# Token batches of 32 in the gate-logit, pool and recurrence projections of a hybrid decoder layer

## The diff under test

The logits, the pool projection and the recurrence projection are computed in the layout of the output product: for each weight tile and each batch of 32 tokens, four matmuls of 256 columns go to the partitions of the four column groups. Batch b of the logits and of yb lies in columns 256b to 256b+255 of the same bank as before; ya has one bank for each batch. The order of the last part follows the batches: of the last two ya tiles, batch 0 is multiplied ahead of batch 1; VectorE forms the pool and the recurrent half of batch 0, and the transposing sums of batch 0 (two squares from thb, two from tha) are interleaved with what is left of ya for batch 1. The last transposing sum of batch 1 (tha) is placed inside the output product of batch 0, after its fourth tile. The squares of one batch are 256 columns; the copies to SBUF are 128 columns on ScalarE, 128 and 256 columns on VectorE. `OUT_ORDER` changes with the new numbering of the chunks.

```diff
--- before.py
+++ after.py
@@ -100,7 +100,8 @@
 
 DIAGS = 4
 
-OUT_ORDER = (0, 1, 4, 5, 2, 3, 6, 7)
+OUT_ORDER = (0, 2, 4, 6, 1, 3, 5, 7)
+YA_LATE = 2
 
 
 def logits(fill):
@@ -319,6 +320,7 @@
             sem(s) for s in ("pooled_ready", "xp_ready", "poolt_done", "poolt_ready", "mixt_done", "mixt_ready"))
         thb_ready, mrg_ready, mgt_done, mgt_act, mgt_dve = (
             sem(s) for s in ("thb_ready", "mrg_ready", "mgt_done", "mgt_act", "mgt_dve"))
+        ya_done = sem("ya_done")
         pst_ready, pst_done, nvar_ready, nsd_ready, xn_ready, h1_ready = (
             sem(s) for s in ("pst_ready", "pst_done", "nvar_ready", "nsd_ready", "xn_ready", "h1_ready"))
         h1t_done, h1t_act, h1t_dve, q_done, q_ready, qt_done, qt_ready, s_ready = (
@@ -334,8 +336,8 @@
         X_BANK, RI_BANK = (0, 1), (2, 3, 4)
         TR_BANK = ((6, 7), (2, 3), (4, 5), (2, 3), (4, 5))
         GR_BANK, GELT_BANK, GLA_BANK, GLB_BANK = 7, (7, 5), 6, 7
-        XP_BANK, POOLT_BANK, MIXT_BANK, YB_BANK, YA_BANK, O_BANK = 5, 5, 5, 5, 4, (3, 2)
-        MGT_BANK, PST_BANK, H1T_BANK = (0, 1), (4, 6, 4, 4), ((0, 1), (0, 1))
+        XP_BANK, POOLT_BANK, MIXT_BANK, YB_BANK, YA_BANK, O_BANK = 5, 5, 5, 5, (4, 1), (3, 2)
+        MGT_BANK, PST_BANK, H1T_BANK = ((0, 6), (7, 7)), (4, 6, 4, 4), ((0, 1), (0, 1))
         Q_BANK, QT_BANK, S_BANK, F_BANK = (5, 5, 3, 3), (3, 3, 2, 2), (6, 4, 6, 0), (5, 3)
         COLS_BANK, LN_BANK, DUP_BANK, WARM_BANK = 7, 7, ((0, 1), (1, 7)), 2
         QUARTERS = HD // 2
@@ -479,9 +481,24 @@
             def own_rows(k):
                 return ht32[:, k, PW - OWN:PW]
 
+            def batch_tile(kind, k, b, out, stationary, start, stop):
+
+                tile = ring[:, ring_slot((kind, k)), :]
+                for g in range(GROUPS):
+                    last = mm(out[g * BATCH:(g + 1) * BATCH, :], stationary[:, b * BATCH:(b + 1) * BATCH],
+                              tile[:, g * GC:(g + 1) * GC], start=start, stop=stop)
+                return last
+
+            def batches_product(kind, k, bank, stationary, total):
+                pe.wait_ge(*ring_full((kind, k)))
+                for b in range(2):
+                    last = batch_tile(kind, k, b, ps[:, bank, b * GC:(b + 1) * GC], stationary,
+                                      k == 0 and b == 0, k == total - 1 and b == 1)
+                last.then_inc(used, 1)
+
             def logits_of(fill):
                 for kind, k in logits(fill):
-                    own_product(kind, range(k, k + 1), GLA_BANK if kind == "gla" else GLB_BANK, own_rows, C)
+                    batches_product(kind, k, GLA_BANK if kind == "gla" else GLB_BANK, own_rows(k), C)
 
             def row_transposes(t):
                 pe.wait_ge(h_ready, t + 1)
@@ -618,7 +635,8 @@
             gates_of(3)
             logits_of(5)
             pe.wait_ge(mixt_ready, POOL_GROUPS)
-            own_product("yb", range(POOL_GROUPS), YB_BANK, lambda g: mixt[:, g, :], POOL_GROUPS)
+            for g in range(POOL_GROUPS):
+                batches_product("yb", g, YB_BANK, mixt[:, g, :], POOL_GROUPS)
 
             pe.wait_ge(alpha_ready, 1)
             pe.wait_ge(ri_evac, 4 * C)
@@ -627,31 +645,43 @@
                     mm(ps[k // 2 * BATCH:(k // 2 + 1) * BATCH, O_BANK[b], k % 2 * P:(k % 2 + 1) * P],
                        own_rows(k)[:, b * BATCH:(b + 1) * BATCH], alpha_ident[:, :], start=k % 2 == 0, stop=False)
 
-            def merged_out(j):
-                return ps[:, MGT_BANK[j // 2], j % 2 * P:(j % 2 + 1) * P]
-
-            for c in range(C):
+            def merged(b, source, start):
+
+                for j in range(2):
+                    bank = MGT_BANK[b][j]
+                    first = start and (j == 0 or bank != MGT_BANK[b][0])
+                    last = mm(ps[:, bank, j * P:(j + 1) * P], source[:, b * GC + j * P:b * GC + (j + 1) * P],
+                              ident[:, :], start=first,
+                              stop=not start and (j == 1 or bank != MGT_BANK[b][1]))
+                return last
+
+            def ya_tile(c, b):
+                pe.wait_ge(*ring_full(("ya", c)))
+                return batch_tile("ya", c, b, ps[:, YA_BANK[b], 0:GC], yat[:, c, :], c == 0, c == C - 1)
+
+            for c in range(C - YA_LATE):
                 pe.wait_ge(ya_ready, c + 1)
-                own_product("ya", range(c, c + 1), YA_BANK, lambda k: yat[:, k, :], C)
+                ya_tile(c, 0)
+                ya_tile(c, 1).then_inc(used, 1)
+            for c in range(C - YA_LATE, C):
+                pe.wait_ge(ya_ready, c + 1)
+                last = ya_tile(c, 0)
+            last.then_inc(ya_done, 1)
             pe.wait_ge(thb_ready, 1)
-            for j in range(HD // P):
-                mm(merged_out(j), thb[:, j * P:(j + 1) * P], ident[:, :], start=j % 2 == 0, stop=False)
-            for b in range(2):
-                pe.wait_ge(mrg_ready, b + 1)
-                for j in (2 * b, 2 * b + 1):
-                    last = mm(merged_out(j), tha[:, j * P:(j + 1) * P], ident[:, :], start=False, stop=j % 2 == 1)
-                last.then_inc(mgt_done, 1)
-
-            def chunk_of(t):
-
-                def rows(k):
-                    at = (k % 4) * P + (k // 4) * OWN
-                    return t[:, at:at + OWN]
-                return rows
+            merged(0, thb, True)
+            ya_tile(C - 2, 1).then_inc(used, 1)
+            pe.wait_ge(mrg_ready, 1)
+            merged(0, tha, False).then_inc(mgt_done, 1)
+            ya_tile(C - 1, 1).then_inc(used, 1)
+            pe.wait_ge(thb_ready, 2)
+            merged(1, thb, True)
+
+            def merged_rows(b, k):
+                at = b * GC + k % 2 * P + k // 2 * BATCH
+                return mgt[:, at:at + BATCH]
 
             pe.wait_ge(mgt_act, 1)
             pe.wait_ge(wo_in, 16 * C)
-            merged_rows = chunk_of(mgt)
 
             def grouped(bank, stationary, moving, start, stop):
 
@@ -662,10 +692,13 @@
 
             def output_product(b, ks):
                 for k in ks:
-                    if b == 0 and k == 2:
+                    if b == 0 and k == 1:
+                        pe.wait_ge(mrg_ready, 2)
+                        merged(1, tha, False).then_inc(mgt_done, 1)
                         pe.wait_ge(mgt_dve, 1)
-                    last = grouped(O_BANK[b], merged_rows(k)[:, b * BATCH:(b + 1) * BATCH], wo[:, k, :], False,
-                                   k == OUT_ORDER[-1])
+                    if b == 1 and k == 0:
+                        pe.wait_ge(mgt_dve, 2)
+                    last = grouped(O_BANK[b], merged_rows(b, k), wo[:, k, :], False, k == OUT_ORDER[-1])
                 return last
 
             def collected(n):
@@ -1009,7 +1042,7 @@
             act.wait_ge(*multiplied("glb"))
             S_.activation(thb[:, :], ps[:, GLB_BANK, :], ACT.Tanh, scale=0.5).then_inc(th_ready, 1)
             act.wait_ge(mgt_done, 1)
-            S_.activation(mgt[:, 0:QUARTERS], ps[:, MGT_BANK[0], 0:QUARTERS], ACT.Copy, scale=0.5).then_inc(mgt_act, 1)
+            S_.activation(mgt[:, 0:P], ps[:, MGT_BANK[0][0], 0:P], ACT.Copy, scale=0.5).then_inc(mgt_act, 1)
 
             def deviation_of(n):
                 act.wait_ge(nvar_ready, n + 1)
@@ -1297,16 +1330,28 @@
                 recurrence(c)
 
 
+            def pool_half(b):
+                cols = slice(b * GC, (b + 1) * GC)
+                V.scalar_tensor_tensor(thb[:, cols], thb[:, cols], 1.0, ps[:, YB_BANK, cols], ALU.add, ALU.mult)\
+                    .then_inc(thb_ready, 1)
+
+            def recurrent_half(b):
+                cols = slice(b * GC, (b + 1) * GC)
+                V.scalar_tensor_tensor(tha[:, cols], tha[:, cols], 1.0, ps[:, YA_BANK[b], 0:GC], ALU.add, ALU.mult)\
+                    .then_inc(mrg_ready, 1)
+
             dve.wait_ge(th_ready, 2)
             dve.wait_ge(*multiplied("yb"))
-            V.scalar_tensor_tensor(thb[:, :], thb[:, :], 1.0, ps[:, YB_BANK, :], ALU.add, ALU.mult).then_inc(thb_ready, 1)
+            pool_half(0)
+            dve.wait_ge(ya_done, 1)
+            recurrent_half(0)
+            pool_half(1)
+            dve.wait_ge(mgt_done, 1)
+            V.tensor_scalar(mgt[:, P:2 * P], ps[:, MGT_BANK[0][1], P:2 * P], 0.5, None, ALU.mult).then_inc(mgt_dve, 1)
             dve.wait_ge(*multiplied("ya"))
-            for half in range(2):
-                cols = slice(half * QUARTERS, (half + 1) * QUARTERS)
-                V.scalar_tensor_tensor(tha[:, cols], tha[:, cols], 1.0, ps[:, YA_BANK, cols], ALU.add, ALU.mult)\
-                    .then_inc(mrg_ready, 1)
+            recurrent_half(1)
             dve.wait_ge(mgt_done, 2)
-            V.tensor_scalar(mgt[:, QUARTERS:], ps[:, MGT_BANK[1], 0:QUARTERS], 0.5, None, ALU.mult).then_inc(mgt_dve, 1)
+            V.tensor_scalar(mgt[:, GC:2 * GC], ps[:, MGT_BANK[1][0], 0:GC], 0.5, None, ALU.mult).then_inc(mgt_dve, 1)
 
             dve.wait_ge(const_in, 32)
             dve.wait_ge(cleared, 4)
```

## The program it belongs to

```python
h = layer_norm(concat([meta, x]), ln_in_g, ln_in_b)          # 528 x 1024
proj = h @ w_in                                              # xr, gate_r, xp, g_logits (2 x 1024)
y_a = rglru_branch(xr, gate_r, ...) @ w_proj_a               # conv, gates, scan over time, GeLU gate
y_b = pool_branch(xp, pool_w, pool_scale) @ w_proj_b         # 512 channels
gates = sigmoid(g_logits)
merged = gates[..., :D_MODEL] * y_a + gates[..., D_MODEL:] * y_b
h = layer_norm(ALPHA * h + merged @ w_out, ln1_g, ln1_b)
ids, wts = peer_retrieve(h, w_q, sub_keys)                   # 8 heads, top 16 of 128 x 128 experts each
ffn = peer_experts(h, ids, wts, expert_u, expert_v)          # gathers rows of u and v, 128 per token
h = layer_norm(ALPHA * h + ffn, ln2_g, ln2_b)
```

## Baseline

| | before |
|---|---|
| median of 3 runs | 365.68 us (365.47 to 367.22) |
| profiled execution, its span | 361.0 us on the slowest core (357.9 to 361.0 over the 8 cores) |
| busy PE / DVE / ACT / POOL | 64% / 68% / 35% / 23% |
| DMA, mean | 308 GB/s |
| chain that ended last | DMA 37%, PE 31%, DVE 16%, issue 7%, POOL 4%, ACT 3% |

### Profiler output for the unedited kernel

One profiled execution on the slowest core, in us unless ns is written; L12 is line 12 of the kernel. 1 busy time (PEld: TensorE's weight loads), 2 busy tenths in 40 slices (PEclk: granted clock), 3 DMA queues, 4 the chain that ended last, 5 costly groups with the idle time before them and its releaser, 6 DMA issues.

```text
span 361.0 us, 5344 instructions; the slowest of 8 cores (357.9 to 361.0 us)
## 1 busy us (share of the span) xinstructions
PE 232.8 (64%) x1986; PEld 139.7 (39%) x1986; DVE 245.4 (68%) x615; ACT 125.0 (35%) x269; POOL 82.7 (23%) x95
## 2 busy tenths in 40 slices
PE   5589999999999999854336654075342253333653
PEld 4256899896897445440013121022010010000332
DVE  2689989567589973668896446985467964444453
ACT  1857537648869911234121100311031200000001
POOL 0000000000040500353317232145333174332500
PEclk9999999999999999986558576578555555555598
DMA  6999999994989999299999999999999999999991
GB/s 186 336 327 336 329 325 323 345 331 156 261 289 289 331 338 328 80 305 318 348 339 334 346 340 343 347 339 314 333 341 339 334 339 349 348 346 324 321 324 45
DMA packets 22491, 111.23 MB, mean 308 GB/s; under 512 B 3088, under 2 KB 3504, under 8 KB 14400
## 3 DMA queue, kind: packets, MB, share of 16 engines
q0 software_dynamic: 10928, 72.37, 59.7%
q1 hardware_dynamic: 11152, 38.33, 32.4%
q10 hardware_dynamic: 384, 0.18, 0.2%
HBM read 110.61 MB, written 0.26 MB: 307 GB/s over the span
## 4 chain that ended last, share of the span: by engine, by line
DMA 37%; PE 31%; DVE 16%; issue 7%; POOL 4%; ACT 3%; POOLq 0%; SPq 0%; DVEq 0%; ACTq 0%
DMA uv<-uv_d,idx 31%; PE ps L462 6%; PE ps L464 6%; PE ps L463 6%; PE ps L659 5%; PE ps L469 5%; DMA uv<-uv_d,last_idx 4%; POOL uv L446 3%; DMA htok<-xs_d 2%; DVE M L1247 1%; PE ps L498 1%; PE ps L596 1%; DVE X L1245 1%; DVE si L1423 1%; DVE eq L1382 1%
## 5 line engine op out<-in xcount | busy, mean ns | idle before, releaser
L659 PE MATMUL ps<-uv,diag 128*32 128x256 f32 x512 | 61.1, 565 | 107.4 <-DVE diag L1481 106.8
L1474 DVE CUSTOM_DVE_ANT_0 junk<-h1dup,uv 128x1024 f32<-128x1024 f32 x64 | 78.5, 1226 | 63.5 <-DMA uv<-uv_d,idx 59.6
L446 POOL DMA_INDIRECT uv<-uv_d,idx x62 | 68.4, 1103 | 137.4 <-PE ps L659 104.7
L659 PEld LDWEIGHTS ps<-uv,diag 128*32 128x32 f32 x512 | 12.9, 133 | 149.2 <-DVE diag L1481 146.8
L1060 ACT ACTIVATE gz<-z 128x1 f32<-128x1 f32 x64 | 12.7, 202 | 131.6 <-DVE z L1474 131.4
L462 PE MATMUL ps<-ht_hi,whi 128*128 128x256 f32 (+1 forms) x128 | 37.0, 289 | 1.3 <-DVE ht_lo L1119 1.3
L464 PE MATMUL ps<-ht_hi,wlo 128*128 128x256 f32 (+1 forms) x128 | 36.5, 285 | 0.0
L463 PE MATMUL ps<-ht_lo,whi 128*128 128x256 f32 (+1 forms) x128 | 36.3, 284 | 0.0
L417 POOL DMA_DIRECT2D wo<-wo_d x8 | 4.4, 582 | 103.5 <-PE ps L464 103.5
L462 PEld LDWEIGHTS ps<-ht_hi,whi 128*128 128x128 f32 x128 | 24.1, 188 | 4.6 <-issue 2.4
L463 PEld LDWEIGHTS ps<-ht_lo,whi 128*128 128x128 f32 x128 | 24.1, 188 | 0.0
(11 more groups left out here) (198 smaller groups left out, 403.8 us busy)
## 6 DMA issues: line engine op xcount, KB each, us to landing
ring<-wgl_d SPq DMA_DIRECT2D x16, 512.0 KB, 18.5
ring<-wq_d SPq DMA_DIRECT2D x16, 512.0 KB, 14.7
ring<-wrnn_d SPq DMA_DIRECT2D x12, 512.0 KB, 18.0
ring<-wgr_d SPq DMA_DIRECT2D x8, 512.0 KB, 15.5
ring<-wpa_d SPq DMA_DIRECT2D x8, 512.0 KB, 8.0
wo<-wo_d POOLq DMA_DIRECT2D x8, 512.0 KB, 11.4
ring<-wxp_d SPq DMA_DIRECT2D x4, 512.0 KB, 15.6
ring<-wpb_d SPq DMA_DIRECT2D x4, 512.0 KB, 15.0
```

The costliest lines, as they stand in the source:

```text
L446: G.indirect_dma_start(uv[j % BUFS][:, :], None, uv_d, bass.IndirectOffsetOnAxis(ap=idx[:, j:j + 1], axis=0))\
L659: last = mm(ps[g * BATCH:(g + 1) * BATCH, bank, 0:GC], stationary, moving[:, g * GC:(g + 1) * GC], start=start, stop=stop)
L1474: V.tensor_tensor_reduce(junk[:, :], h1dup[:, j // BATCH_SLOTS, :], uv[j % BUFS][:, 0:D], 1.0, 0.0, ALU.mult, ALU.add, z[:, j:j + 1]).then ...
```

## Forecast, written ahead of the run

TensorE was taken to bound up to 118 us, then VectorE recurrences, then a short TensorE chain to batch 0's output product, with gathers behind. Terms 0.8 + 0 + 0.3 = +1.1 us gave 366.8 us, range 365.4 to 368.2.

## Measured

Run time went up by 0.52%.

| | before | changed |
|---|---|---|
| median | 365.87 us (5 runs) | 367.80 us (5 runs) |
| ratio, 95% interval | | 1.0052 (1.0033 to 1.0071) |
| span of the profiled execution | 361.0 us | 365.3 us |
| busy PE / PEld / DVE / ACT, us | 232.8 / 139.7 / 245.4 / 125.0 | 235.0 / 145.8 / 246.1 / 125.0 |
| PE instructions (matmuls) | 1986 | 2322 |

One of the five runs of before (382.06 us), and one each in three of the later series (before again, and two of the experiments), fell in a slower state of the chip; the medians count such runs, the ratios leave them out.

A forecast was written before the change was run, and what follows sets the result against it.

The forecast's parts named there:

- the class that had 0.22: Whole kernel: the outcome "slower", given chance 0.22, beside within 0.5% at 0.70 and faster at 0.08.
- tail +0.3 us: Last ya tile to batch 0's result: 6.8 us becomes 7.05, waits filled with batch 1's work also on the path; +0.3 us.
- The slow case of the prediction: Whole kernel: more small matmuls that stall on weight loads could give 368.5 us; no separate chance given.
- logits +0.8 us: TensorE ahead of the last gates: fourteen logit tiles at 0.06 us more each put +0.8 us on the path.
- between the gates and the last recurrence: about 0: Behind the last gates: twelve tiles add 0.7 us, less 0.46 for deferred batch 1, against 0.30 us idle; about 0.
- What moves the first gather moves the end: End of batch 0's retrieval: the gathers start there, so what moves that point moves the kernel's end; no size of its own.
- The strongest case for the other side: Stage from 110 to 122 us: ScalarE ends it, hiding the logits' delay, and pieces overlap sums better; 365.3 us, no separate chance.

## Afterwards

### Why the prediction was right in its range and wrong in its sum

The change was forecast as 1.1 us slower (366.8 us, within 0.5% the likeliest); it came out 1.9 us slower at 367.8 us, ratio 1.0052 with an interval of 1.0033 to 1.0071. Direction and range (365.4 to 368.2 us) held; the size was too small, and the measured ratio lies just over the 0.5% within which the forecast put it with a chance of 0.70, in the class that had 0.22. Two of the three terms were mis-sized, in opposite directions (0.5 us too much and 1.0 us too little), so the range held in part by luck.

**The main cause: the new order alternates two shapes of matmul on TensorE, right on the path that starts the gathers.** From the last recurrence output on VectorE to the first statistics of batch 0 the kernel before took 7.10 us and the changed one 8.42 us, on all eight cores. Between these two points the changed kernel goes eight times from matmuls with 32 stationary columns in column groups to matmuls with 128 stationary columns or back. With exactly the same instructions sorted so that two switches are left, the stretch took 7.42 us (0.17 us for each switch taken away), and the kernel 367.24 us, no longer distinguishable from before (ratio 1.0004, 0.9985 to 1.0023). With four more switches, again with the same instructions, it took 9.09 us (0.17 us for each one added), and the kernel 369.43 us. Amount of work and number of instructions are the same in these three, and in none of them does the chain of this stretch wait for another engine once TensorE has started, so what is left is the sequence. The Trainium skill, page "TensorEngine Tiling (Array Packing)", section Key Properties, says that changing the tiling mode drains TensorE; the trace agrees, and its price here is the 0.17 us. The runs don't separate such a drain from a weight load that can't be hidden at the switch; they price the two together.

**Step "tail +0.3 us": mechanism half right, size wrong; it was +1.32 us.** The prediction took each piece at the price that it has in a row of its own kind: 0.464 us for a tile of one batch, about 0.49 for a pair of sums. In alternation they took 0.57 and 0.64 us in the chain; the cost of the switches between them was put at nothing. That the work of batch 1 which fills the waits is itself on the path was foreseen and is true: with the old order and the new layout the stretch took 6.99 us, and a piece of ya moved behind the last recurrence made it 7.42 us. The account is then: layout -0.11, one piece of ya on the path +0.43, six switches +1.00, together +1.32 us. What the order was able to save, the wait of the output product for the copy on ScalarE, had been about 0.1 us: before, the output product started 1.08 us after the first of the two last pairs of sums (133.09 to 134.17), and 0.99 us (132.94 to 133.93) in the kernel with the layout alone. The slow case of the prediction, many small matmuls that stall on weight loads, isn't it either: the layout alone has the same small matmuls and a stretch no longer than before.

**Step "logits +0.8 us": too large; it was about +0.3 us, and not a price per tile.** The prediction charged 0.06 us for each of 14 tiles (its own two figures, 0.93 and 0.86, differ by 0.07, which would make 1.0 us). In the chain a block of one tile takes 1.01 us as two halves and 1.00 us as two batches, and a block of seven 6.16 and 6.18 us: (6.16 - 1.01)/6 = 0.858 and (6.18 - 1.00)/6 = 0.863 us for a further tile, so the new form is no dearer. The 0.93 came from a run of eight pieces (3.71 us) divided by eight, which spreads the start and end of the run over its pieces; the 0.86 came from a block of two tiles (1.72 us) that has no switch at its start, because the pool's input projection ahead of it has 64 stationary columns too. There the new layout puts a switch from 64 columns to 32, and the block takes 1.86 us; behind the last two tiles of gate_r, also of 64 columns, it does so again, and 3.58 us become 1.87 + 1.86 = 3.73. Those two switches are the +0.3 us. With logits and pool projection in halves again both blocks had their old length, and the stretch of TensorE from the pool's input projection to the last gates went from 56.5 back to 56.35 us.

**Step "between the gates and the last recurrence: about 0": right in the result, not in its terms.** From the last big product to the last recurrence output it is 13.0 us before and after, and TensorE takes up the last ya tile 0.28 us after that instruction's start in both. But the 0.7 us that the prediction charged for twelve tiles didn't come: from the first of the last logit tiles to the first ya tile TensorE took 6.31 us before and 6.08 after. The matmuls that add the scaled input to the output banks, which stand ahead of the ya tiles, have 32 stationary columns, so with the new layout the two switches around them are gone (with logits and pool projection in halves again, one of the two is back, and it is 6.20 us). Its idle time ahead of the last ya tile grew from 0.30 us to 0.97 on most cores, which is 0.43 for the piece that was put off, 0.23 for this, and nothing for the tiles.

**"What moves the first gather moves the end": right as far as it can be measured.** From the first statistics to the first gather it is 10.75 us in both. The terms give 0.3 + 1.32 = 1.6 us, and the times give 1.9 us with an interval of 1.2 to 2.6 us (0.33% to 0.71% of 366 us), so no further cause is needed; against the later median of before, 366.91 us, it would be 0.9 us, so the times alone don't fix the size. From the first gather to the last output the profiled execution of before took 208.4 us, against 211.8 after; but that execution was a quick one: its slowest core took 361.0 us, and in the later runs of the same kernel the slowest core never took less than 363.7 us. So this difference is no effect of the change. The strongest case for the other side, that the delay of the logits would be hidden by ScalarE, didn't come about: between the last gates and the last recurrence nothing got shorter.

### What to carry to other kernels

Interleaving on TensorE to fill waits costs a switch in each direction when the filler has another number of stationary columns than its surroundings: count the switches on the critical path (here 0.17 us each, fp32, at a granted clock of 1.00) against the wait to be filled, and keep matmuls of one shape together. When a layout changes the number of stationary columns, look at its neighbours as well: it can add a switch in one place and remove one in another. Take the price of a piece from its pace in a row and the price of a run from its start and end, as two terms; a mean over one run mixes them and misleads for runs of other lengths. To bring a first batch forward, work of the second batch has to go behind the first batch's result, not only behind its last input.

### What the runs showed of the hardware

- A switch between 32-column group matmuls and 128-column matmuls cost 0.17 us in fp32, in both directions of the test (6 fewer: -1.00 us; 4 more: +0.67 us). A pair of 128x128 squares took 0.64 us between pieces of the other kind and 0.50 us (1.98/4) in a row of its own.
- A switch from 64 stationary columns to 32 shows too: two tiles behind other matmuls of 64 columns take 1.72 us in two halves and 1.86 us in four column groups. Between matmuls of 128 columns the two forms take the same, 1.01 and 1.00 us for one tile and 6.16 and 6.18 us for seven.
